# Finished expert rows kept in device memory and fetched per token, in place of a one-hot scatter matmul in each expert turn

### What is the reference?

```python
def swiglu(h, w_gate_up, w_down):
    gt, up = jnp.split(h @ w_gate_up, 2, axis=-1)
    return (jax.nn.silu(gt) * up) @ w_down          # 1024 -> 2 x 2816 -> 1024

def moe_swiglu(h, w_router, b_router, w_gate_up, w_down):
    logits = (h @ w_router).astype(jnp.float32) + b_router.astype(jnp.float32)
    top_v, top_i = lax.top_k(logits, TOP_K)         # 2 of 8
    top_w = jax.nn.softmax(top_v, axis=-1)
    gates = jnp.sum(jax.nn.one_hot(top_i, N_EXPERTS) * top_w[..., None], axis=-2)
    y = jnp.zeros_like(h)
    for e in range(N_EXPERTS):
        y = y + gates[..., e:e + 1] * swiglu(h, w_gate_up[e], w_down[e])
    return y
...
    x = x + g2 * moe_swiglu(hx, ...)                # latent tokens, layer 1
    return rmsnorm(x, final_norm_g)
```

### What does the change do?

Turns other than the last no longer scatter. ScalarE stores `yp` (128 slots x 1024) by DMA into a table `y_rows` in device memory, at a block of its own for each turn. VectorE computes once, ahead of the loop (`addresses`), which row of the table belongs to each token's first and second expert; a token whose row is not stored (its expert is the last turn's) is pointed at a block of zeros, and ten blocks of zeros are stored during the dense layer. In the last turn GpSimd waits for the stores and issues four indirect DMAs of 128 rows each, and VectorE adds them to `xT` with eight additions between weight units 28 and 30 (`collect`). The last turn's own result is still split and scattered on TensorE behind the loop. The transposes that make `spread` are left in the last turn alone. The splitting of `yp` (two operations of ScalarE and two of VectorE in a turn) also goes from the other turns. Some semaphores are shared between the layers, which is left out of the diff below.

```diff
--- before.py
+++ after.py
@@ -160,6 +160,12 @@
         tokc = put("tokc", [P, LTB])
         slot_tok = put("slot_tok", [P, 1], mybir.dt.uint32)
         hx_rows = nc.dram_tensor("hx_rows", (LAT, D), f32).ap()
+        NOROW = 2 * NE * P
+        y_rows = nc.dram_tensor("y_rows", (NOROW + P, D), f32).ap()
+        row_of = put("row_of", [P, 2, LTB], mybir.dt.uint32)
+        zeros = put("zeros", [P, P])
+        UNSTORED = 2 * NE + 1 - (NE - 1)
+        rowcalc = put("rowcalc", [P, 5, 2, LTB])
 
         hH = put("hH", [P, KT, TOK], f32r)
         hL = put("hL", [P, KT, TOK], f32r)
@@ -238,6 +244,7 @@
         actT = [u(f"actT{x}", 7168 + 2816 * i, [P, NHT, P], f32r) for i, x in enumerate("HL")]
         outsb = u("outsb", 0, [P, LTB, D], region=h_at)
         yp = u("yp", 1024, [P, D], region=l_at)
+        collected = [hxtok, outsb]
         sqf = u("sqf", 2048, [P, D], region=l_at)
         ssf = u("ssf", 3072, [P, LTB], region=l_at)
         rsf = u("rsf", 3080, [P, LTB], region=l_at)
@@ -360,6 +367,9 @@
         lg_ready = sem("lg_ready")
         lg_tp = sem("lg_tp")
         yh_out = sem("yh_out")
+        y_stored = sem("y_stored")
+        col_in = sem("col_in")
+        zeros_made = sem("zeros_made")
         spread_tp = sem("spread_tp")
         spread_ready = sem("spread_ready")
         down_mm = sem("down_mm")
@@ -566,6 +576,11 @@
             for n in range(RAW, BASE):
                 sp.wait_ge(*released(n - RAW))
                 load(sp, n, stream[n][0], stream[n][2], stream[n][3])
+                if stream[n][:2] == ("mlp", 0) and stream[n][2] % 2 == 1 and stream[n][2] // 2 < UNSTORED:
+                    block = (NE - 1 + stream[n][2] // 2) * P
+                    sp.wait_ge(zeros_made, 1)
+                    sp.dma_start(y_rows[block:block + P, :].rearrange("p (a b) -> p a b", b=P),
+                                 zeros[:, :].unsqueeze(1).to_broadcast([P, D // P, P])).then_inc(y_stored, 16)
                 if n == 2 * RAW + 4:
                     sp.dma_start(const[:, C_COS:NCONST], const_tab[:, C_COS:NCONST]).then_inc(trig_in, 16)
                     sp.dma_start(rbias[:, :], moe_b_router.to_broadcast([P, NE])).then_inc(small_in, 16)
@@ -987,11 +1002,6 @@
                     last = mm(o, spread[:, b * P:(b + 1) * P], t[:, half * NCOL:(half + 1) * NCOL], start=part == 0, stop=part == 1)
                 return last
 
-            def scatter(b):
-                for half in range(2):
-                    last = scatter_part(bank[6 + half][:, :], b, half)
-                last.then_inc(scatter_mm, 1)
-
             def broadcast_rows(b0, col):
 
                 for m in range(KT):
@@ -1009,9 +1019,10 @@
             def slots(item, last_turn):
 
                 pe.wait_ge(here_ready, item + 1)
-                for b in range(LTB):
-                    tp(bank[1][:, b * P:(b + 1) * P], here[:, b, :], ident)
-                if not last_turn:
+                if last_turn:
+                    for b in range(LTB):
+                        tp(bank[1][:, b * P:(b + 1) * P], here[:, b, :], ident)
+                else:
                     pe.wait_ge(pick_ready, item + 2)
                     for b in range(LTB):
                         mm(bank[1][:, 258:259], pick[:, b, :], tokc[:, b:b + 1], start=b == 0, stop=b == LTB - 1)
@@ -1061,20 +1072,12 @@
                         if b == 0:
                             pe.wait_ge(hte_ready, 2 * item + half + 1)
                         contract(item, 4 * b + half, bank[0][:, :], half)
-                    if b == 0:
-                        pe.wait_ge(y_ready, 2 * item + 2)
-                        pe.wait_ge(spread_ready, item + 1)
-                        pe.wait_ge(xacc_ready, 2 * item + 1)
-                        scatter(0)
-                    else:
+                    if b:
                         transposes(item, b - 1)
                     if b < WIDE:
                         pe.wait_ge(act_ready, item * NB + (b + 2))
                         for half in range(2):
                             contract(item, 4 * b + 2 + half, bank[1][:, :], half)
-                    if b == 0:
-                        pe.wait_ge(xacc_ready, 2 * item + 2)
-                        scatter(1)
                 for n in range(DN):
                     w = expert_high(item, 2 * GU + n)
                     pe.wait_ge(actT_ready, item * NB + ((2 * n + 1) // 4 + 3))
@@ -1095,7 +1098,7 @@
                         transposes(item, WIDE)
                         slots(item, last_turn)
                     if n == 6 and not last_turn:
-                        pe.wait_ge(xacc_ready, 2 * item + 3)
+                        pe.wait_ge(hte_ready, 2 * item + 2)
                         pe.wait_ge(xg_in, 16 * item + 16)
                         for half in range(2):
                             for j in range(4):
@@ -1105,11 +1108,10 @@
             with pe.Fori(0, final) as item:
                 turn(item, False)
             turn(final, True)
-            pe.wait_ge(xacc_ready, 2 * final + 3)
             broadcast_rows(2, lambda m: vec[:, V_FIN + m:V_FIN + m + 1]).then_inc(grow_fin, 1)
-            pe.wait_ge(spread_ready, final + 2)
+            pe.wait_ge(spread_ready, 1)
             for half in range(2):
-                pe.wait_ge(y_ready, 2 * final + half + 3)
+                pe.wait_ge(y_ready, half + 1)
                 scatter_part(bank[last_bank(half)][:, :], 0, half).then_inc(scatter_mm, 1)
             for half in range(2):
                 scatter_part(bank[last_bank(2 + half)][:, :], 1, half).then_inc(scatter_mm, 1)
@@ -1117,14 +1119,21 @@
 
         @block.gpsimd
         def _(gp):
+            nc.gpsimd.memset(zeros[:, :], 0.0).then_inc(zeros_made, 1)
             gp.wait_ge(route_ready, 1)
             final = gp.value_load(nitems[0:1, 1:2], min_val=NE - 1, max_val=2 * NE - 1)
             gp.wait_ge(hx_stored, 16 * 4)
             with gp.Fori(0, final) as item:
-                gp.wait_ge(idx_ready, item + 1)
+                gp.wait_ge(idx_ready, item + 2)
                 gp.sem_inc(tok_ready, 1)
                 gp.indirect_dma_start(xg[:, :], None, hx_rows[:, :],
                                       bass.IndirectOffsetOnAxis(ap=slot_tok[:, 0:1], axis=0)).then_inc(xg_in, 16)
+            gp.wait_ge(y_stored, 16 * final + 16 * UNSTORED)
+            gp.sem_inc(tok_ready, 1)
+            for r in range(2):
+                for b in range(LTB):
+                    gp.indirect_dma_start(collected[r][:, b, :], None, y_rows[:, :],
+                                          bass.IndirectOffsetOnAxis(ap=row_of[:, r, b:b + 1], axis=0)).then_inc(col_in, 16)
 
 
         @block.scalar
@@ -1405,6 +1414,7 @@
                     cs = slice(half * NCOL, (half + 1) * NCOL)
                     sc.dma_start(hx_rows[b * P:(b + 1) * P, cs], hxtok[:, b, cs]).then_inc(hx_stored, 16)
             high_to(SBASE + 2)
+            sc.wait_ge(y_stored, 16 * UNSTORED)
 
             sc.wait_ge(wdiff_ready, 1)
             act_fn(rt[:, 88:90], rt[:, 88:90], ACT.Exp).then_inc(wexp_ready, 1)
@@ -1471,7 +1481,10 @@
                 if not last_turn:
                     for p in range(2):
                         high(item, p, ahead=True)
-                for half in range(2):
+                if not last_turn:
+                    sc.wait_ge(yp_ready, 2 * item + 2)
+                    sc.dma_start(y_rows[bass.ds(item * P, P), :], yp[:, :]).then_inc(y_stored, 16)
+                for half in range(2) if last_turn else ():
                     sc.wait_ge(yp_ready, 2 * item + half + 1)
                     act_fn(y[0][:, half * NCOL:(half + 1) * NCOL], yp[:, half * NCOL:(half + 1) * NCOL], ACT.Copy).then_inc(yh_out, 1)
 
@@ -1480,7 +1493,7 @@
             turn(final, True)
             warm(ACT.Sqrt)
             for b in range(LTB):
-                sc.wait_ge(xacc_ready, 2 * final + (b + 4))
+                sc.wait_ge(xacc_ready, b + 1)
                 act_fn(sqf[:, :].rearrange("p (k t) -> p k t", k=4), xT[:, 4 * b:4 * b + 4, 0:CTX], ACT.Square,
                        accum_out=ssf[:, b:b + 1]).then_inc(fsq_ready, 1)
                 sc.wait_ge(fsq_ready, b + 1)
@@ -1949,10 +1962,6 @@
             link(V.tensor_scalar(nitems[0:1, 1:2], mxc[0:1, :], float(NE - 1), None, ALU.add))
             dve.sem_inc(route_ready, 1)
             low_to(SBASE + 2)
-            for part in y:
-                last = V.memset(f(part[:, :]), 0.0)
-            last.then_inc(y_ready, 2)
-            V.memset(f(spread[:, :]), 0.0).then_inc(spread_ready, 1)
             for half in range(2):
                 gathered_low(0, half)
             dve.wait_ge(wexp_ready, 1)
@@ -1964,11 +1973,34 @@
             for r in range(2):
                 link(V.tensor_tensor(gatecol[:, :, r * NE:(r + 1) * NE], gat, tie, ALU.add))
 
-            def accumulate(b):
-                for half in range(2):
-                    v = xt_tokens(b, half)
```

(70 more changed lines are left out.)

### What does the profiler show before the change?

The page is one execution under the profiler, slowest core; times in us unless marked ns, Lnnn a source line. Parts: engine busy times, 40 slices in busy tenths (PEclk is TensorE's granted clock), DMA queues, the critical chain, the costliest instruction groups (busy, mean ns, idle before and its releaser), DMA issues.

```text
span 1724.6 us, 21833 instructions
## 1 busy us (share of the span) xinstructions
PE 1660.8 (96%) x8267; PEld 1331.2 (77%) x8267; DVE 1150.9 (67%) x1261; ACT 905.2 (52%) x885; POOL 6.9 (0%) x11
## 2 busy tenths in 40 slices
PE   5999999999999999799999999999999999999998
PEld 2688658988888887688577888888888888888886
DVE  3784455622222333693458889898988989898987
ACT  3523533412222223535237777687777767777775
POOL 0000000000000000000000000000000000000000
PEclk9999999999999999899899999999999999999999
DMA  9526483233222223143855989899998989899894
GB/s 352 165 88 217 145 308 112 90 106 98 93 84 93 98 86 98 50 147 98 287 177 201 366 297 384 316 388 350 351 393 306 386 315 385 323 379 396 305 389 160
DMA packets 214549, 404.34 MB, mean 234 GB/s; under 512 B 8240, under 2 KB 80216, under 8 KB 214488
## 3 DMA queue, kind: packets, MB, share of 16 engines
q1 hardware_dynamic: 212464, 398.61, 64.7%
q0 software_dynamic: 1008, 3.67, 0.5%
q10 hardware_dynamic: 1016, 1.20, 0.2%
HBM read 401.36 MB, written 2.10 MB: 234 GB/s over the span
## 4 chain that ended last, share of the span: by engine, by line
PE 92%; DVE 3%; ACT 2%; DMA 1%; issue 1%; SPq 0%; DVEq 0%; ACTq 0%
PE bank L1036 19%; PE bank L606 12%; PE bank L607 12%; PE bank L608 12%; PE bank L1085 10%; PE bank L1040 10%; PE bank L1091 5%; PE bank L631 2%; PE bank L760 2%; PE bank L743 1%; PE bank L1006 1%; PE bank L987 1%; DMA raw<-in_w_in_dram 1%; PE bank L645 1%; PE bank L749 1%
## 5 line engine op out<-in xcount | busy, mean ns | idle before, releaser
L1976 DVE TENSOR_TENSOR wL<-raw,wH 128x2048 fp32r<-128x2048 f32 x262 | 594.2, 2287 | 79.8 <-ACT wH L1439 79.6
L1439 ACT ACTIVATE wH<-raw 128x2048 fp32r<-128x2048 f32 x262 | 500.5, 1918 | 148.5 <-PE bank L1040 77.3
L1036 PE MATMUL bank<-wH,hTeH 128*128 128x512 f32 x704 | 281.7, 400 | 0.0
L1036 PE MATMUL bank<-wH,hTeL 128*128 128x512 f32 x704 | 279.1, 396 | 0.0
L1516 DVE TENSOR_TENSOR wL<-raw,wH 128x2048 fp32r<-128x2048 f32 (+1 forms) x67 | 151.1, 2257 | 189.5 <-ACT wH L1157 189.2
L606 PE MATMUL bank<-hH,wH 128*128 128x512 f32 (+1 forms) x624 | 233.8, 375 | 15.9 <-DVE wL L1516 8.9
L607 PE MATMUL bank<-hL,wH 128*128 128x512 f32 (+1 forms) x624 | 233.4, 374 | 0.0
L608 PE MATMUL bank<-hH,wL 128*128 128x512 f32 (+1 forms) x624 | 231.6, 371 | 0.0
L1157 ACT ACTIVATE wH<-raw 128x2048 fp32r<-128x2048 f32 (+1 forms) x67 | 126.1, 1882 | 140.9 <-PE bank L608 128.2
L1040 PE MATMUL bank<-wL,hTeH 128*128 128x512 f32 x704 | 193.4, 396 | 0.0
L1040 PEld LDWEIGHTS bank<-wL,hTeH 128*128 128x128 f32 x704 | 132.6, 188 | 32.5 <-DVE wL L1976 0.3
(11 more groups left out here) (263 smaller groups left out, 2073.5 us busy)
## 6 DMA issues: line engine op xcount, KB each, us to landing
raw<-in_moe_w_gate_up_dram SPq DMA_DIRECT2D x160, 1024.0 KB
raw<-in_moe_w_down_dram SPq DMA_DIRECT2D x88, 1024.0 KB
raw<-in_w_mod_dram SPq DMA_DIRECT2D x48, 1024.0 KB
raw<-in_w_in_dram SPq DMA_DIRECT2D x22, 1024.0 KB
raw<-in_ffn_w_gate_up_dram SPq DMA_DIRECT2D x44, 512.0 KB
raw<-in_moe_w_gate_up_dram SPq DMA_DIRECT2D x32, 512.0 KB
raw<-in_ffn_w_down_dram SPq DMA_DIRECT2D x11, 1024.0 KB
raw<-in_w_out_dram SPq DMA_DIRECT2D x8, 1024.0 KB
```

The lines of the kernel that those rows point to most:

```text
L1036: mm(o, hTe[m][:, k, :], w[:, i, :], start=k == 0 and m == 0, stop=False)
L1439: act_fn(wH[:, half, :], raw[:, n % RAW, :], ACT.Copy).then_inc(high_ready, 1)
L1976: V.tensor_tensor(wL[:, half, :], raw[:, n % RAW, :], f(wH[:, half, :]), ALU.subtract).then_inc(unit_ready, 1)
```

### How fast was the old version?

| | us |
|---|---|
| median of 3 runs (lowest, highest) | 1728.08 (1727.88, 1728.3) |
| the profiled execution's own time | 1727.35 |
| its span in the trace | 1724.6 |
| TensorE busy | 1660.8 (96%) |
| TensorE weight loads (overlapping) | 1331.2 (77%) |
| VectorE busy | 1150.9 (67%) |
| ScalarE busy | 905.2 (52%) |
| GpSimd busy | 6.9 (0%) |
| mean granted TensorE clock, share of full speed | 0.985 |

### Faster or slower?

Run time stayed within half a per cent, down by 0.32%.

| | before | changed |
|---|---|---|
| median, us (lowest, highest of 7 runs) | 1728.08 (1724.31, 1728.68) | 1721.86 (1720.61, 1724.32) |
| ratio to before (95% interval) | | 0.9968 (0.9956, 0.998) |
| span of the profiled execution, us | 1724.6 | 1720.0 |
| TensorE busy, us | 1660.8 | 1647.1 |
| bytes moved by DMA, MB | 404.34 | 415.36 |

The account below looks back on a forecast made before the run. TensorE was taken to bound the expert turns, as long as the weights keep up. Savings of 17.6 us minus 5.2 us of losses gave about 12.4 us saved: 1715.7 us predicted, range 1710 to 1724.

Parts of the forecast that it names:

- What TensorE no longer does: Expert turns: 64 scatter matmuls (14.9 us) and 14 spread transposes (2.7 us) leave TensorE, shortening the end directly.
- The store costs nothing on the path: Each turn's store of 0.5 MB was priced only as bytes on DMA queues already 96% busy, expected to keep up.
- The address arithmetic: Ahead of the first turn's unit 2: 17 small VectorE operations, 3.5 us, stalling TensorE about 2.2 us, once.
- The last turn: Final expert turn: about 2 us of stall from additions, and 1 us lost to shared DMA queues.
- The eight additions: Last turn, between down units: 5.4 us of VectorE work against a 3 us lead, about 2 us of stall.
- The four fetches: Last turn: 2 MB of fetches share the busy DMA queues with the weights, 1 us lost.
- DMA as the floor of a turn: Rival: in the turns the 17.6 us become waits for weights; added traffic leaves about 1740 us; chance of slower 0.06.

### Why was the prediction wrong in size?

The direction was right, and the size was off by more than a factor of two: 12.4 us were forecast, the kernel gained 5.5 us (ratio 0.9968, interval 0.9956 to 0.998). Its 1721.86 us lie inside the stated range of 1710 to 1724 us, but the range was not made wide for what filled it. The main cause is that TensorE's weights had less lead than the forecast gave them: work put in front of the engines that prepare them, and rows fetched beside their transfers, turned into waits of TensorE that gave back about 15 us of a saving of about 19 us. The largest share, 5.6 us, is the store of `yp` in ScalarE's order, which the forecast put at nothing; the fetches of the last turn took 4.3 us, the address arithmetic 4.1 us and the eight additions 1.1 us. Each of the four was measured by a run that moves it or leaves it out.

- **What TensorE no longer does: right, a little too small.** Eight scatter matmuls and two transposes were put at 2.25 us a turn. With the store issued by GpSimd, so that TensorE waits for nothing in the six middle turns, a turn takes 96.53 us, against 98.93 us before (593.56 us over six): 2.40 us saved. Counted over seven such turns, and 1.87 us for the last, which keeps its transposes, that is 18.7 us; 17.6 us were forecast. Of the 2.40 us, 1.87 us are the matmuls (8 at 0.233 us between starts) and 0.22 us the transposes, which the forecast had put at 0.38 us from their overlapping durations. The last 0.3 us is not traced to an instruction.

- **The store costs nothing on the path: this step was missing, and it was the largest.** The forecast held what changes beside TensorE in an ordinary turn to be off the path, and priced the store only as bytes. But ScalarE issues it, behind a wait for both halves of `yp`, and in front of rounding weight unit 2. In the kernel before, ScalarE began unit 2 at 3.6 us of the turn, needed 1.9 us, and TensorE wanted it at 6.5 us; in the changed kernel it begins at 4.0 us, and TensorE, without the first scatter, wants it at 5.6 us, about 0.3 us before it is done. Of the lead that was lost, 0.9 us went by TensorE's earlier demand and 0.4 us by the store in place of the split. The middle turns shrink by 1.46 us instead of 2.40 us. With the same store issued by GpSimd they took 579.15 us instead of 584.77 us: 5.6 us, at the same bytes. The Trainium skill says in "DMA: Bandwidth & Descriptors", section "Anatomy of one DMA — SWDGE (gpsimd) path", that the DMA engines do not wait on semaphores and that any wait happens on the issuing sequencer before dispatch; the trace agrees for this store from ScalarE, which is idle for 2.95 us ahead of its next work. An activation table load of 1.28 us also stands between the store and unit 2, in the kernel before as well. The stall needs both. In the last turn of the changed kernel the store stands in the same place without the load, unit 2 begins at 2.5 us, and TensorE does not wait for it; with the load but the store on GpSimd it begins at 2.7 us, and TensorE does not wait either. Taking away the load in place of the store was not tried in the other turns.

- **The address arithmetic: right as a stall, wrong in what follows it.** The forecast put some 17 small VectorE operations (18 ran) in front of the first turn's unit 2. A stall of 2.2 us was forecast, and 2.23 us were measured. But behind it TensorE's granted clock is 0.50, its level of 1.2 GHz instead of 2.4, and matmuls start 0.43 us apart instead of 0.23; the excess over the next starts adds up to 1.6 us. This slow stretch was no term of the sum. With the arithmetic moved to the last turn the stall and the low clock were both gone and the first turn was shorter by 4.07 us. The two levels are those that the Trainium skill gives in "TensorE: Matmul & The Clock Gate", Part 1; the windows of this trace agree with 0.50 and 1.00.

- **The last turn: 3 us were forecast, 5.35 us were lost.** The eight additions were put at 2 us, too much, and cost 1.07 us (the last turn is 101.12 us, and 100.05 us without them). The four fetches were put at 1 us, too little, and cost 4.3 us (96.84 us without them). The forecast had read that the queues are 96% busy over a turn, and took the mean for the room. In the first part of a turn there is no room: at the same place of the last turn the DMA moves 388 GB/s without the fetches and 391 GB/s with them. So 2 MB of rows push the weights back, at most by their own time, 2.1 MB at 388 GB/s being 5.4 us as an estimate; why 4.3 us of it reached TensorE and not all is not shown. The Trainium skill states in "DMA: Bandwidth & Descriptors", section "Issuing engines are not separate DMA queues", that transfers started by different engines run on the same 16 DMA engines and interleave; this pair of windows agrees.

- **DMA as the floor of a turn, the strongest way to the other side: wrong for the middle turns.** A turn of 96.53 us with the store in it, and with no wait of TensorE, shows that the queues were no floor at that length; they moved 370 GB/s in such a turn. The forecast expected 363 GB/s, which leaves out the store itself, and counted 9 MB more traffic where 11.0 MB were added. Neither slip entered the sum. How much shorter a turn could become before they are was not tried.

The pieces add up: 18.7 us saved less 5.6, 4.1 and 5.4 us is 3.6 us, and the trace of the changed kernel is 3.9 us shorter from the first expert matmul to the last turn's `yp`. The 0.3 us between them lie in the first turn: with the arithmetic moved away it is 96.88 us, 2.71 us shorter than the 99.59 us before, and not 2.40 us. Ahead of that stretch and behind it the spans differ by -1.1 and +0.4 us; the part ahead ran between 919.0 and 922.1 us in traces of the same code, so its difference cannot be told from that scatter.

### What carries over to other kernels?

When work leaves the busiest engine, redo the lead of each engine that feeds it at that very place: the feeder's deadline moves forward by what was removed, and a wait or an issue that stood harmless in its order becomes the path. Here 19 us of matmuls taken away were worth 5.5 us, and moving one store to an idle engine's queue was worth as much again (1716.5 us against 1721.86 us). Read the room of a shared queue in the stretch where the new transfer falls, not as a mean over the turn, and put one-time work where it overlaps a wait that comes anyway: in the last turn of this loop the address arithmetic still made TensorE wait 1.64 us, but the turn was no longer for it (101.04 against 101.12 us), since its weights were late for the fetches.

### What did the runs show of the hardware?

- A wait of TensorE of 2.2 to 2.7 us in a stretch at full clock was followed by a granted clock of 0.50, in two places: in the changed kernel at 932 to 934 us behind a wait of 2.23 us, and at 1629 to 1632 us behind one of 2.66 us, in the kernel with GpSimd's store. Behind the last turn's waits of 1.34 us and less in the changed kernel, and of 1.64 us with the address arithmetic moved there, the clock stayed at 1.00. A forecast that prices the wait of 2.23 us at its own length was short by 1.6 us here.
- A short wait costs more than the idle time that its row names: the matmul behind a wait of 0.21 us started 0.38 us late, and the next one 0.11 us late again, 0.49 us in all.
- The last 0.3 us of each turn's saving shows as slightly closer matmuls: from one set of transposes to the next, before and changed, 11.67 us and 11.62 us for the same work. Its cause was not tried.
